# Router shift logits formed in one product with a broadcast shift, in place of a two-row product and a spreading product

## The edit

Job "sv", its bank and VectorE's copy are gone. Job "sl" is now the first of the projection: for each of the two conditions it multiplies the shift column of each of 8 slices, broadcast to 128 stationary columns, by the router weights (128x36), so that the 128 partitions each hold the row at once. In layer 1 it stands behind the transposes and their evictions. VectorE adds the bias after clearing the expert rows, before the residual's first block.

```diff
     def project_out(l):
-        return [("o", l, 0), ("sl", l), ("o", l, 1), ("rt", l)] + [("o", l, m) for m in range(2, KD)] + [("sq", l)]
+        return [("sl", l), ("o", l, 0), ("o", l, 1), ("rt", l)] + [("o", l, m) for m in range(2, KD)] + [("sq", l)]
...
-    jobs += [("sv", 0)] + project_out(0) + experts(0)
+    jobs += project_out(0) + experts(0)
...
-    jobs += [("sv", 1)] + [("mT", f) for f in range(8)]
+    jobs += [("mT", f) for f in range(8)]
...
-            def shift_products(l):
-                b = issue("sv", l)
-                pe.wait_ge(*taken("mod", l, 3))
-                for k in range(KD):
-                    ins = mm(b[0:2, 0:ROUTES], modT[:, l, 3, k, :], wr[:, l, k, :], start=(k == 0), stop=(k == KD - 1))
-                ready(ins)
-
             def project_out(l):
                 w = [weight("out", (l, half)).rearrange("p (k n) -> p k n", k=4) for half in range(2)]
+                b = issue("sl", l)
+                pe.wait_ge(*taken("mod", l, 3))
+                for j in range(2):
+                    for k in range(KD):
+                        ins = mm(b[:, j * ROUTES:(j + 1) * ROUTES], modT[:, l, 3, k, j:j + 1].to_broadcast([P, P]),
+                                 wr[:, l, k, :], start=(k == 0), stop=(k == KD - 1))
+                ready(ins)
+
...
-                    if m == 0:
-                        b = issue("sl", l)
-                        pe.wait_ge(*taken("sv", l))
-                        for j in range(2):
-                            ins = mm(b[:, j * ROUTES:(j + 1) * ROUTES], ident[0:2, j:j + 1].to_broadcast([2, P]),
-                                     shift_logits[0:2, 0, :], start=True, stop=True)
-                        ready(ins)
...
-            shift_products(0)
             for m in range(4):
                 pe.wait_ge(*taken("hmT", m))
                 pe.wait_ge(*taken("pv", 2, m))
...
-            shift_products(1)
             for f in range(8):
                 b = issue("mT", f)
...
-                    if name == "o" and m == 0:
-                        shift_rows_logits(l)
...
                 o_(v.memset(hrow[0], 0.0))
                 done(v.memset(hrow[1], 0.0), "rows_clear")
-
-            def shift_products(l):
-                dve.wait_ge(*computed("sv", l))
-                take(v.tensor_copy(shift_logits[0:2, 0, :], bank("sv", l)[0:2, 0:ROUTES]), "sv", l)
-
-            def shift_rows_logits(l):
                 dve.wait_ge(*computed("sl", l))
                 take(tt(shift_logits[:], bank("sl", l)[:, 0:2 * ROUTES].rearrange("p (j n) -> p j n", j=2),
                         bc(br[:, l], 1, [P, 2, ROUTES]), ALU.add), "sl", l)
...
-            shift_products(0)
             before_experts(0)
...
-            shift_products(1)
             dve.wait_ge(S("gate_gain"), 1)
```

## The program it belongs to

```python
def trunk_layer(x, mod, P, l, ctx):
    sh1, sc1, g1, sh2, sc2, g2 = jnp.split(mod, 6, axis=-1)
    ...
    x = x + g1 * out                      # out: the mixer's output projection
    h = rms_norm(x, P['norm_ffn'][l]) * (1 + sc2) + sh2
    x = x + g2 * hier_moe(h, P, l)        # router: h @ w_group + b_group, h @ w_expert + b_expert
```

## The kernel as it stood

| what | value |
|---|---|
| time, median of 3 runs (lowest to highest) | 1562.29 us (1561.88 to 1566.29) |
| time of the profiled execution | 1566.29 us |
| its span | 1564.5 us |
| TensorE busy (PE) | 1299.5 us, 83% |
| TensorE weight load busy (PEld) | 802.7 us, 51% |
| VectorE busy | 528.9 us, 34% |
| ScalarE busy | 338.9 us, 22% |
| chain that ended last | PE 59%, DMA 18%, DVE 13%, issue 6% |

### One profiled run, no edit

How to read it: one execution, slowest core, us unless ns; L and a number is a source line. 1 busy time by engine, 2 the same in 40 slices (tenths; PEclk the granted TensorE clock), 3 DMA queues, 4 the chain that set the end, 5 groups by cost and what they waited for, 6 DMA issues and landing times.

```text
span 1564.5 us, 16751 instructions
## 1 busy us (share of the span) xinstructions
PE 1299.5 (83%) x6338; PEld 802.7 (51%) x6338; DVE 528.9 (34%) x1066; ACT 338.9 (22%) x722; POOL 130.2 (8%) x146
## 2 busy tenths in 40 slices
PE   5999798999985998788499997979778769988862
PEld 3545585356883333232256546978767733333322
DVE  3010662322233111101456906677762421111114
ACT  2100313323231111111225313131323211111111
POOL 2400000000011111110000001000000111111100
PEclk9999888889986999999699999899898869999995
DMA  9952476055635999995614200000017459999943
GB/s 346 321 173 90 181 197 249 1 216 219 239 137 189 406 391 417 419 418 238 205 54 161 68 14 1 1 28 1 1 43 267 168 197 412 399 418 418 418 191 121
DMA packets 81301, 329.78 MB, mean 211 GB/s; under 512 B 18791, under 2 KB 19985, under 8 KB 56512
## 3 DMA queue, kind: packets, MB, share of 16 engines
q1 hardware_dynamic: 66224, 300.54, 49.4%
q0 software_dynamic: 14992, 28.10, 5.5%
HBM read 321.09 MB, written 30.58 MB: 225 GB/s over the span
## 4 chain that ended last, share of the span: by engine, by line
PE 59%; DMA 18%; DVE 13%; issue 6%; ACT 2%; SPq 1%; POOL 0%; DVEq 0%; ACTq 0%; POOLq 0%
PE psum L910 20%; PE psum L1232 11%; PE psum L1002 9%; DMA ring<-in_moe_w_up 6%; DMA arena<-in_moe_w_up 5%; PE psum L1258 3%; DMA wide<-in_moe_w_up 3%; PE psum L934 3%; PE psum L997 2%; DVE arena L2294 1%; DVE wide L2254 1%; PE psum L941 1%; DMA arena<-h_rows,slot_token 1%; PE psum L1218 1%; DMA arena<-y_rows 1%
## 5 line engine op out<-in xcount | busy, mean ns | idle before, releaser
L910 PE MATMUL psum<-wide,ring 128*128 128x384 f32 x704 | 241.4, 503 | 8.5 <-ACT wide L1514 5.1
L910 PEld LDWEIGHTS psum<-wide,ring 128*128 128x128 f32 x704 | 166.9, 240 | 74.8 <-issue 15.5
L1232 PE MATMUL psum<-arena 128*64 128x512 f32 x480 | 158.1, 650 | 26.3 <-DMA ring<-in_moe_w_up 12.5
L1232 PE MATMUL psum<-ring,arena 128*64 128x512 f32 x384 | 137.9, 633 | 13.4 <-DMA wide<-in_moe_w_up 7.9
L1002 PE MATMUL psum<-ring 128*128 128x128 f32 x872 | 116.2, 292 | 17.6 <-issue 8.2
L1002 PEld LDWEIGHTS psum<-ring 128*128 128x128 f32 x872 | 110.2, 205 | 22.9 <-issue 13.1
L2167 DVE TENSOR_TENSOR arena<-arena,psum 128x256 f32<-128x256 f32 x34 | 14.3, 421 | 315.3 <-ACT arena L1666 315.3
L910 PE MATMUL psum<-ring,wide 128*128 128x512 f32 (+2 forms) x336 | 116.1, 507 | 0.0
L1232 PEld LDWEIGHTS psum<-arena 128*64 128x64 f32 x480 | 49.1, 149 | 109.1 <-issue 105.9
L1232 PE MATMUL psum<-wide,arena 128*64 128x512 f32 x224 | 88.9, 614 | 7.7 <-DMA arena<-in_moe_w_up 7.7
L910 PEld LDWEIGHTS psum<-ring,wide 128*128 128x128 f32 x336 | 58.3, 190 | 57.2 <-issue 56.4
(11 more groups left out here) (488 smaller groups left out, 1687.6 us busy)
## 6 DMA issues: line engine op xcount, KB each, us to landing
ring<-in_ada_w SPq DMA_DIRECT2D x24, 2048.0 KB, 11.0
arena<-in_moe_w_gate SPq DMA_DIRECT2D x28, 1024.0 KB
arena<-in_moe_w_up SPq DMA_DIRECT2D x28, 1024.0 KB
arena<-in_moe_w_down SPq DMA_DIRECT2D x28, 1024.0 KB, 22.7
ring<-in_moe_w_gate SPq DMA_DIRECT2D x24, 1024.0 KB
ring<-in_moe_w_up SPq DMA_DIRECT2D x24, 1024.0 KB
ring<-in_moe_w_down SPq DMA_DIRECT2D x24, 1024.0 KB, 20.6
ring<-in_w_in_odd SPq DMA_DIRECT2D x7, 2048.0 KB, 8.5
```

The source lines that it names most:

```text
L910: ins = mm(out, lhs(k), rhs(k), start=(k == 0), stop=(k == n - 1))
L1232: ins = mm(psum[half, 2 + s, :].rearrange("p (w f) -> p w f", w=2), hg[s][:, k, half], buffers[UNITS[q][h] % BUFFERS][0][:, :, k, :], star ...
```

## Measured

Slower: a run takes 0.57% more time than it did.

| | before | changed |
|---|---|---|
| time, median (lowest to highest) | 1562.09 us (1560.97 to 1566.29), 4 runs | 1570.84 us (1565.18 to 1572.67), 4 runs |
| ratio, 95% interval | | 1.0057 (1.0040 to 1.0076) |
| span of the profiled execution | 1564.5 us | 1569.0 us |
| TensorE busy, weight load busy | 1299.5, 802.7 us | 1301.8, 808.8 us |
| VectorE busy | 528.9 us | 528.8 us |

A forecast was written before the change was run, and what follows sets the result against it. The prediction took TensorE as the path through the output projection in both layers. Layer 0 at +2.2 us and layer 1 at +2.6 us summed to about +4.8 us, giving 1567.1 us, range 1563.5 to 1569.5.

The forecast's parts named there:

- TensorE is the path, so a delay of the projection shifts the expert loads: Output projection, both layers: TensorE waits run almost without gap; second expert loads issue at its last block, waiting up to 43.6 us.
- 32 records at 0.098 us each, 3.15 us in layer 0: Layer 0, ahead of the projection: new products priced like the router's six same-shape records, adding about 3.15 us; layer net +2.2 us.
- Removing the old product ahead of the projection gains part of its 0.61 us: Layer 0, before the projection: dropping 16 two-column records saves 0.61 us, less because they partly ran during an eviction wait.
- Removing the spreading product gains 0.56 us: Behind projection block 0, each layer: dropping the four records there saves 0.56 us.
- In layer 1 the new records take the slow start over, and block 0 falls back to 5.5 us: +2.6 us: Layer 1, after the wait: new records take 4.7 us, block 0 drops from 7.05 to 5.53 us, 0.56 goes; net +2.6 us.
- The strongest way to the other side, loads at the pace of the two-column ones (0.038 us each): Both layers: 32 records take only 1.2 us, and layer 1's warm the clock at block 0's gain; kernel ends at 1561.5 us.

## Looking back

### Why the time came out above the range

The changed kernel took 1570.84 us against 1562.09, 8.8 us more (ratio 1.0057), and in a second comparison 1571.33 against 1561.74, 9.6 us more (ratio 1.0073, from 1.0051 to 1.0096). The forecast was 1567.1 us, 4.8 us more, with a range up to 1569.5. The direction and the place were right; the size was little more than half of what came. Two steps failed, and both were about TensorE's clock: that the new records of layer 0 would run at the full clock, and that those of layer 1 would bring the clock up for the projection behind them.

**The main cause.** The change puts 32 records per layer (128 stationary columns, 36 moving) on TensorE's path, right where TensorE has just waited, and they run at half clock for most of their time in layer 0 and for all of it in layer 1. In two profiled executions of the changed kernel they took 5.5 and 5.6 us in layer 0 and 7.0 us in layer 1. With the same records put ahead of the wait instead, where layer 0 ran them at the full clock in 3.69 us and layer 1 hid them in a wait, the kernel took 1558.0 us against 1558.2 for the kernel before (ratio 0.998 to 1.003). So the whole measured loss, within about 3.4 us, goes away with the place. How much of it is clock and how much is the work itself is read from the stretches that follow, not from totals.

**The account of both layers.** From the last product ahead of the change to the sum of squares behind the projection, the changed kernel took 12.1 us more than before (57.19 - 51.21 + 60.68 - 54.54):

| part | layer 0 | layer 1 |
|---|---|---|
| 32 records at the full clock (3.69 us measured) | +3.69 | +3.69 |
| their time at half clock (5.53 and 7.01 less 3.69) | +1.84 | +3.32 |
| two projection blocks, old spreading product among them, now without (11.91 - 11.57, 12.14 - 13.09) | +0.34 | -0.95 |
| start after the wait | +0.10 | +0.08 |
| sum | +5.97 | +6.14 |

The 11.57 and 13.09 us are read from the chain before, block 0's start to the router's product, 419.33 - 407.76 and 1197.91 - 1184.82; the second of these rows is

```profile
1197.91 0.59 PE psum L1141 x6
```

At the full clock two blocks without the spreading product took 10.52 us, when the records stood ahead of the wait. So of the 11.91 us another 1.4 are clock, and of the 12.14 us 1.6, about as much as the kernel before also lost there (13.09 - 11.57 = 1.5). Of the 12.1 us, then, some 6.6 are clock (1.8 + 1.4 in layer 0, 3.3 + 0.1 in layer 1) and 5.5 are the work itself. With the 3.49 us that 32 such records took at the full clock in another place, behind block 0 in layer 1, the share of the clock is 0.4 us larger.

**Step by step.**

- *TensorE is the path, so a delay of the projection shifts the expert loads.* Held: the wait of the second pair of loads for the projection grew from 43.6 to 49.4 us, and over both layers from 81.6 to 92.9. The total moved by somewhat less than the two stretches, by 8.8 and 9.6 us for 12.1 and 12.5. The intervals of the two ratios are 6.2 to 11.9 and 8.0 to 15.0 us, so a small gain elsewhere is neither shown nor ruled out.
- *32 records at 0.098 us each, 3.15 us in layer 0.* This step failed, in two parts. At the full clock 32 in a row took 3.49 to 3.69 us, 0.109 to 0.115 each (in groups of 8 it was 0.101). And the full clock was not granted: it fell about 1.5 us into the run in both profiled executions, which made 5.53 us of them and cost block 0 and 1 another 1.4. The pace came from a row of six records between wide blocks, at the full clock, and that a run of 32 behind a wait would have the same clock was assumed without a reason given. Layer 0 cost +6.0 us, where +2.2 was forecast.
- *Removing the old product ahead of the projection gains part of its 0.61 us.* Wrong, by little: it ran while an eviction was awaited anyway. With it moved far ahead the kernel took 1561.8 us against 1561.7, and the stretch was 0.1 us longer.
- *Removing the spreading product gains 0.56 us.* Too small: two blocks with it took 11.57 us, and without it 10.52 in the kernel that had the records ahead of the wait, both at the full clock. The 1.05 us are its own 0.56 and 0.49 in the blocks beside it; what made those longer is not shown.
- *In layer 1 the new records take the slow start over, and block 0 falls back to 5.5 us: +2.6 us.* This step failed too, in its mechanism: the records bore the lower clock, but did not end it. The clock was still at its lower level after 7.0 us of them, where 4.7 us were forecast, and the projection's first 3.4 us ran slow as well, so that its first two blocks took 12.14 us, where about 11.0 follow from the forecast. Layer 1 cost +6.1. Layer 0 missed by 3.8 us and layer 1 by 3.5.
- *The strongest way to the other side, loads at the pace of the two-column ones (0.038 us each):* did not occur; with 128 stationary columns a record took 0.109 us or more in one run. The Trainium skill, "TensorE: Matmul & The Clock Gate", section "Back-to-back issue gap", says that the spacing of load-and-multiply pairs is set by both; the rows agree, as 36 moving columns with 2 stationary ones took 0.038 us a record and with 128 stationary ones 0.098 to 0.115.

**What stood ahead of the clock's falls and rises.** Measured: with six times the moving columns in the same records and the same place, the clock never fell in layer 0, and in layer 1 it rose 3.5 us after their start; records and two blocks together took 16.45 and 18.19 us against 17.44 and 19.15 with 36 columns. Number, place and wait were the same, so in layer 1 it was the few moving columns of the records that went with the low clock. In one run behind a full block, without a wait, it fell after 3 us in layer 0 and as the run ended in layer 1. In groups of 8 between wide blocks in layer 1 it did not fall.

What makes it fall in layer 0 is not shown. A wait of 0.93 us with wide work behind it brought no drop. A wait of 0.94 us with the narrow run behind it brought one twice. The narrow run ahead of the wait brought none in 3.7 us, but the same run behind a full wide block brought one after 3 us. And once, with the narrow records in groups behind the blocks, a wait of 1.8 us was followed by a drop 0.7 us into block 0, before any of these records had run. So neither a wait directly ahead nor a narrow run is needed for a drop, and a narrow run alone does not always bring one. Each of these but the changed kernel was seen in one execution. The places in layer 0 differ in the transfers too: ahead of the wait the DMA engines were nearly idle until the last 1.2 us of the records, and in the other two places they were busy for most of the run. With 216 columns they were as busy and the clock stayed at 1.00, so transfers alone do not bring the drop; whether they matter beside narrow records no run tells.

The Trainium skill, "TensorE: Matmul & The Clock Gate", section "What's actually happening", says that the clock is set "based on how busy the PE has been recently", and that the lower level is the default from which activity releases it. By that rule the low start of layer 1 behind waits is as expected, and the trace agrees (0.50 after a wait of 8.0 us and one of 3.9 us). The narrow records do not agree with it if busy is read as the profile's busy share: that was 1.00 through 7.0 us of them, and the clock stayed at 0.50.

### What to carry to other kernels

Before small products are merged into fewer steps, ask where they ran. The first step of the two-step form stood in a wait and cost nothing, and the one-step form cost nothing either once it stood there (ratio 1.0004); on the path the stretches of the two layers were 12.1 us longer and the kernel 8.8 us. Price narrow matmuls with many stationary columns by a row of their own shape and length of run, and by the clock that the run will have in its place, read from a trace. Where no wait can hide them, other places on the path helped less: in groups of 8 behind blocks 0 to 3 they cost 8.4 us by the stretches, in one run behind block 0 9.3, and the totals (7.8 and 8.3 us more than before) do not tell these kernels from the changed one.

### What the runs showed of the hardware

- A run of 36-column fp32 records fully busy for 7.0 us left the granted clock at 1.2 GHz, in two executions, and 216-column records in the same place were at 2.4 GHz after 3.5 us.
- Behind a wide block of 5.5 us at the full clock and without any idle time between, the clock fell to 1.2 GHz 3.0 us into a run of 36-column records, and the next wide block took 6.60 us against 5.36.
- Records with 216 moving columns took 0.19 us each and with 36 columns 0.115 (6.08 and 3.69 us for 32, both at the full clock, in different places): six times the columns for 1.6 times the time.
- Between wide blocks, records with a broadcast stationary column took about as long as records with a stored block: 0.81 us for 8 against 0.59 for 6, 0.101 and 0.098 each.
